# Four tiles normed at the start of the MLP behind a differential-attention mixer, instead of in its last head

### What is the reference?

```python
def rms_norm(x, g):
    xf = x.astype(jnp.float32)
    y = xf * lax.rsqrt(jnp.mean(xf * xf, axis=-1, keepdims=True) + EPS)
    return (y * g.astype(jnp.float32)).astype(x.dtype)

def sq_relu_mlp(h, w_up, w_down):                 # w_up 1024 x 4096, w_down 4096 x 1024
    return jnp.square(jax.nn.relu(h @ w_up)) @ w_down

for i in range(DEPTH):                            # DEPTH = 4
    h = rms_norm(x, norm_mix_g[i])
    # even i: o = diff_prompt / diff_sample (8 heads, two softmax maps each)
    # odd i:  o = swa_prompt / swa_sample
    x = x + o
    x = x + sq_relu_mlp(rms_norm(x, norm_mlp_g[i]), mlp_w_up[i], mlp_w_down[i])
return rms_norm(x, final_norm_g), ...
```

### What was edited?

Two places of the code that lays out ORDER. In mixer A, tiles 4 to 7 are no longer put down for norming when their sum is done, but put on the hold list, ahead of tiles 8 to 16. In the MLP behind it, one held tile of group 0 is put down for norming ahead of each of the first four up pieces (SQ 1.5, HN 3.5 and NT 4.8 us later by the list's own clock), and in the first quarter of group 0 all eight pieces of tokens 0 to 511 come before all eight of tokens 512 to 1023; before, the two took turns. The new order of these 16 pieces holds behind mixer A only. Tiles 8 to 16 are put down from the hold list as before, one every fourth piece.

```diff
@@ sum_half, mixer A @@
             t = item[3]
-            if t < 8:
+            if t < 4:
                 order.normalise(("M", self.li, 0), t)
+            elif t < 8:
+                order.hold.append((("M", self.li, 0), t))
             else:
                 order.hold.append((("M", self.li, 1), t))
@@ stage_M @@
         for fq in range(4):
-            for fcc in range(8):
-                for m, (m0, m1) in enumerate(MOV[tg]):
+            wide = [(fcc, m) for fcc in range(8) for m in range(len(MOV[tg]))]
+            if li % 2 == 0 and (tg, fq) == (0, 0):
+                wide.sort(key=lambda x: x[1])
+            if True:
+                for fcc, m in wide:
+                    m0, m1 = MOV[tg][m]
+                    if order.hold and order.hold[0][0] == ("M", li, 0):
+                        order.normalise(*order.hold.pop(0))
                     if fq == 0 and fcc == 0:
                         for t in range(m0 // 128, (m1 + 127) // 128):
                             order.need(("NT", ("M", li, tg), t))
```

### What did one profiled run look like?

The page is one execution under the profiler, slowest core; times in us unless marked ns, Lnnn a source line. Parts: engine busy times, 40 slices in busy tenths (PEclk is TensorE's granted clock), DMA queues, the critical chain, the costliest instruction groups (busy, mean ns, idle before and its releaser), DMA issues.

```text
span 3394.0 us, 73476 instructions; the slowest of 8 cores (3385.6 to 3394.0 us)
## 1 busy us (share of the span) xinstructions
PE 3202.3 (94%) x24063; PEld 1766.4 (52%) x24434; DVE 1773.0 (52%) x3415; ACT 1460.9 (43%) x2787; POOL 790.3 (23%) x1392
## 2 busy tenths in 40 slices
PE   5899997999998999999999999889999989999999
PEld 4666664444444554444457666544444455444444
DVE  5455666545346664354454655664444556534444
ACT  4566667313124762131247666652221267412212
POOL 2555544111110001111135555521111100011110
PEclk9999999999999999999999999999999999999999
DMA  7655454769365338483686556446675542755653
GB/s 165 95 83 91 79 82 65 91 79 119 52 92 78 43 52 112 57 117 52 88 109 96 82 82 93 75 72 82 93 92 80 74 63 40 99 70 92 108 79 91
DMA packets 565388, 285.53 MB, mean 84 GB/s; under 512 B 304378, under 2 KB 522468, under 8 KB 565028
## 3 DMA queue, kind: packets, MB, share of 16 engines
q0 software_dynamic: 275648, 173.24, 40.4%
q1 hardware_dynamic: 289380, 107.57, 16.5%
HBM read 360.10 MB, written 43.78 MB: 119 GB/s over the span
## 4 chain that ended last, share of the span: by engine, by line
PE 85%; issue 4%; DVE 4%; ACT 3%; DMA 3%; SPq 0%; POOL 0%; DVEq 0%; ACTq 0%; POOLq 0%
PE ps L1354 26%; PE ps L1387 25%; PE ps L1187 6%; PE ps L1142 6%; PE ps L1112 4%; PE ps L1337 3%; PE ps L1317 3%; PE ps L1159 3%; PE ps L1222 3%; PE ps L1268 2%; ACT ARENA L1493 1%; DVE ARENA L1690 1%; PE ps L1246 1%; DMA RING<-mlp_w_down 1%; PE ps L1281 1%
## 5 line engine op out<-in xcount | busy, mean ns | idle before, releaser
L1354 PE MATMUL ps<-HT,RING 128*128 128x512 bf16 (+1 forms) x5022 | 915.1, 341 | 6.7 <-issue 2.0
L1561 DVE TENSOR_TENSOR X<-ps,X 128x512 f32<-128x512 f32 x832 | 569.2, 689 | 638.4 <-PE ps L1387 461.5
L1387 PE MATMUL ps<-RING,ARENA 128*128 128x512 bf16 x4008 | 885.2, 379 | 6.9 <-DMA RING<-mlp_w_down 2.0
L1550 ACT ACTIVATE ARENA<-ps 128x512 f32<-128x512 f32 (+1 forms) x640 | 320.7, 522 | 1250.5 <-PE ps L1354 1238.6
L1354 PEld LDWEIGHTS ps<-HT,RING 128*128 128x128 bf16 x5120 | 431.2, 98 | 490.3 <-issue 7.0
L1387 PEld LDWEIGHTS ps<-RING,ARENA 128*128 128x128 bf16 x4096 | 399.6, 98 | 482.7 <-issue 5.0
L1830 DVE TENSOR_TENSOR ARENA<-ARENA 128x512 bf16<-128x512 f32 (+1 forms) x640 | 372.1, 599 | 526.6 <-ACT ARENA L1550 526.3
L1493 ACT ACTIVATE ARENA<-ps 128x1024 bf16<-128x1024 f32 (+2 forms) x608 | 554.2, 961 | 146.2 <-PE ps L1112 144.5
L1850 POOL DMA_DIRECT2D RING<-mlp_w_up x128 | 113.0, 885 | 1278.8 <-PE ps L1387 431.1
L1142 PE MATMUL ps<-ARENA 128*128 128x129 bf16 x4640 | 328.6, 220 | 18.7 <-DVE ARENA L1690 14.3
L1142 PEld LDWEIGHTS ps<-ARENA 128*128 128x128 bf16 x4640 | 287.6, 98 | 73.1 <-issue 40.8
(11 more groups left out here) (119 smaller groups left out, 2569.1 us busy)
## 6 DMA issues: line engine op xcount, KB each, us to landing
RING<-mlp_w_up POOLq DMA_DIRECT2D x128, 512.0 KB, 9.6
RING<-mlp_w_down POOLq DMA_DIRECT2D x128, 512.0 KB, 15.3
a_k_prompt<-ARENA SPq DMA_DIRECT2D x128, 128.0 KB, 2.0
a_v_prompt<-ARENA SPq DMA_DIRECT2D x128, 128.0 KB, 2.1
RING<-a_w_qkv POOLq DMA_DIRECT2D x48, 256.0 KB, 7.3
RING<-b_w_qkv POOLq DMA_DIRECT2D x18, 512.0 KB, 8.1
X<-x_prompt SPq DMA_DIRECT2D x16, 512.0 KB, 8.8
y_prompt<-ARENA SPq DMA_DIRECT2D x16, 512.0 KB, 2.7
```

The lines of the kernel that those rows point to most:

```text
L1354: m = pe.matmul(PS[bank][:, 0:m1 - m0], ring_w(w, 256)[:, c, (fcc % 2) * 128:(fcc % 2) * 128 + 128], hT_ap(c, m0, m1), start=(c == 0), sto ...
L1387: m = pe.matmul(PS[bank][0:R, :], AT_ap(fcc, lc, lc + R), ring_o(w, fcc % 2, dh), start=(fcc == 0), stop=(fcc == 7))
L1550: act.activation(out=rel_ap(relus % 3, m1 - m0), in_=PS[BANK[it]][:, 0:m1 - m0], func=AF.Relu).then_inc(a_relu.sem, a_relu.up(it[1:]))
L1561: return dve.tensor_tensor(X[0:R, t, dh * 512:dh * 512 + 512], PS[bank][0:R, :], X[0:R, t, dh * 512:dh * 512 + 512], ALU.add)
```

### How fast was the old version?

| | |
|---|---|
| timed runs, us | 3397.51, 3456.05, 3647.12 (median 3456.05) |
| profiled execution: its own time, us | 3395.05 |
| its span (slowest core), us | 3394.0 |
| cores, spans, us | 3385.6 to 3394.0 |
| TensorE matmul busy | 3202.3 us, 94% |
| VectorE busy | 1773.0 us, 52% |
| ScalarE busy | 1460.9 us, 43% |
| TensorE's share of the chain that ended last | 85% |
| L1354, "up" matmuls, busy | 915.1 us |
| L1387, "down" matmuls, busy | 885.2 us |
| L1450, squares for the norm, ScalarE, x153 | 157.4 us |
| load of an up weight / a down weight into the ring, issue to landing (median) | 9.6 us / 15.3 us |

### What was expected?

TensorE was taken to bound the whole program, but ScalarE to hold up mixer A's last head. Sum: 3395 - 7 (two A layers) + 2 (late weights and transposes) = 3390 us, expected between 3379 and 3403.

### What happened to the run time?

New time over old: 1.0036, so close to no change.

The change makes the kernel slower. The ratio of its time to that of the kernel before is 1.0036, with a 95% interval of 1.0025 to 1.0047, so 8 to 16 us more, against a forecast of 5 us less. The times lie between 3404.67 and 3413.10 us, those of before between 3393.45 and 3397.51 us. Some executions of every kernel here, but for one, ran with the cores of a die at a lower clock and took far longer; all ratios and ranges leave them out, and the medians over everything (3410.28 us, before 3426.78 us) can't be set against each other.

The account below looks back on a forecast made before the run.

Parts of the forecast that it names:

- TensorE waits for ScalarE in mixer A's last head: Mixer A's last head: exponentials and norms share ScalarE, attention waits for it, TensorE busy only 14.81 and 14.24 of 20 us.
- four norms less are worth 3.5 us there: Mixer A's last head: removing 6.9 us of ScalarE and 5.1 us of VectorE saves 3.5 us per A layer, ceiling 5.8.
- TensorE runs without a gap once the MLP has begun: MLP behind mixer A: TensorE runs piece after piece, ScalarE has time to spare; no separate cost charged for the norms' work.
- the transposes of tiles 6 and 7: MLP start: queued behind the last attention transpose, they end about 15 or 16 us in; ninth piece waits nil to two microseconds.
- the late down weights and the late transposes: MLP behind mixer A: down weights requested later and closer together, plus any transpose wait, charged 1 us per layer for both.
- The strongest way to the other side: MLPs behind mixer A: late down weights and late transposes each stop TensorE some 4 us per layer, about 3404 us; no chance given.

### Why was the prediction wrong?

The main cause is the ring of weights. The new order of the first sixteen up pieces uses each up weight in two pieces and then in two more, eight pieces later, so none of their slots comes free until ten pieces are done. Three down weights are then requested from 24 us into the MLP on, instead of from 8, within 4.3 us of each other instead of 15.6; on the slowest core they land 5.8, 14.3 and 16.6 us later, and the first down block waits for them. It takes up to 35.8 us instead of 27.6 in the first MLP behind mixer A and 35.4 us in the second. With these three loads replaced by tiny ones in both MLPs behind mixer A, the changed kernel ran at 0.9992 (0.9980 to 1.0004) of the time before, where the change whole stands at 1.0036 (1.0025 to 1.0047); with the new order alone, and no norm moved, it stood at 1.0030 (1.0017 to 1.0042).

Point by point:

- That TensorE waits for ScalarE in mixer A's last head, and that four norms less are worth 3.5 us there: the size was right. Over the eight cores the first MLP began at 578.8 us on average instead of 582.4, 3.6 us earlier. The reason given is not shown, and the trace points rather to VectorE. In the last 60 us before that MLP, on average over the cores, the waits of TensorE that VectorE ended last fell from 10.7 to 7.6 us, and those that ScalarE ended last from 5.2 to 4.9. The move took off 6.9 us of ScalarE and 5.1 us of VectorE. Both were nearly full there (from 550 to 560 us on core 2 of the kernel before, VectorE was busy for 9.8 us and ScalarE for 9.3), so ScalarE can have had a part. No run took the work off one of them alone.
- That TensorE runs without a gap once the MLP has begun, so that the norms are free there: wrong, and the second step that failed, a term put at nothing. The forecast looked at ScalarE's room alone. VectorE had little: four moved scalings of 1.28 us, and that of tile 8 right behind them, stood in the way of the additions that free the banks of the output sums. TensorE waited 2.6 to 3.0 us for them on every core, in each of the two MLPs, and the first up block grew from 31.1 to 34.5 us in the first MLP and to 34.7 us in the second. This took back the gain of the last head, so that even without the late loads the kernel only came out even. With the norms put back into the last head and the new order kept, the block was at 31.1 us again (31.3 in the second).
- That the transposes of tiles 6 and 7 end 15 or 16 us after the MLP's start, and the ninth piece waits for up to two microseconds: the trace lists no such wait, but by luck. On core 2 three transposes went ahead of the last one of the attention, and only that of tile 7 stood behind it; it landed at 598.6, 19.2 us after the start, and the ninth piece began at 598.81. That piece had itself been held up by 2.9 us of waits for VectorE. As an estimate from these figures, without them it would have been due near 596 and would have waited for the transpose instead. With the norms moved but the old order kept, the wait was in the open, 12.2 us for the second piece.
- That the late down weights and the late transposes cost 1 us in a layer together: this is the step that failed and cost most. The mechanism was named, and the price was taken far too low: the first down block alone grew by 2.5 to 8.2 us a layer over the cores, by 8.2 and 7.8 us on the core that the profile after is of. Two things were missed. Three loads issued within 4.3 us do not each land in the time that one takes (5.2 to 7.7 us in this stretch before): the last took 16.6 us. And a long wait costs more than its length, because the clock falls behind it.
- The strongest way to the other side, late down weights and late transposes at some 4 us each in both layers, gave 3404 us, 1 to 9 us below the times measured and just outside the range that was given. Its number was close in part by luck: the transposes showed no wait, the down weights cost up to twice as much, and VectorE's 3.4 us a layer were not in it.

The clock, in windows of the kernel after, core 2:

```profile
615.00:620.00 5.00, 0.00 (x0) 0.00 (x0) 1.01 (x2) 1.27 (x4) 0.52 (x1) 1.00 1.49 145
620.00:622.00 2.00, 1.46 (x4) 0.66 (x5) 0.00 (x0) 0.00 (x0) 0.00 (x0) 0.55 1.88 121
622.00:624.00 2.00, 1.93 (x5) 0.45 (x3) 0.00 (x0) 0.00 (x0) 0.00 (x0) 0.60 1.51 73
624.00:626.00 2.00, 1.42 (x6) 0.64 (x8) 0.62 (x2) 0.00 (x0) 0.00 (x0) 1.00 1.27 149
```

TensorE was idle for 5.6 us, came back at a granted clock of 0.55 to 0.60 for 4 us, mostly the lower of its two levels, 1.2 GHz, and was at 2.4 GHz from 624 us on. Matmuls of 379 ns took up to 635 ns there. Averaged over the window from 620 to 640 us the clock is 0.91, which is 20 x 0.09 = 1.8 us; with 6.2 us of waits that makes 8.0 of the 8.2 us. Not every core paid this: on cores 1, 5 and 7, whose longest single wait in the first down block was 1.6 to 2.2 us, the clock was granted whole from 612 to 628 us, and the block grew by no more than 0.5 us above its waits. The Trainium skill, page "TensorE: Matmul & The Clock Gate", section "HAM oscillation — how this bites in real kernels", describes this pattern: a wait for a load makes the array fall back to 1.2 GHz, so that the work behind the wait starts slow. The trace of core 2 agrees, with 635 against 379 ns.

### What carries over to other kernels?

Before a loop over blocks is turned round, ask when each weight is used for the last time, and not only when what it needs is ready: a buffer's slot comes free with its last reader, and in a ring the next weights start from there. Price a late load as one of several in a burst, and add the clock that a long wait costs; a wait of 5.6 us was worth some 7.4 here (5.6 plus the 1.8 us of clock). And work moved from a crowded engine to a stretch where it has room still passes through the other engines of that stretch: look at the pitch of each, not at the one relieved.

### What did the runs show of the hardware?

- In the first MLP of the kernel before, over the eight cores, loads of 512 KB written land in 5.2 to 5.6 us where the next goes out 6.9 us or more later, and in 6.5 to 7.7 us where it follows after 1.9 us. In the kernel with the change, where three go out within 4.3 us and two more behind them, the first takes 5.4 to 7.4, the second 9.8 to 14.3 and the third 11.5 to 16.6 us. In the kernel with the two up loads cut to 16 KB each, these small ones needed 2.9 to 13.0 us to land, the most on the core where the down loads were latest: behind a burst a small transfer can be late too. The Trainium skill, page "DMA: Bandwidth & Descriptors", section "Issuing engines are not separate DMA queues", says that all transfers end up on the same 16 DMA engines and interleave there, whichever engine started them. The trace agrees: on core 2 of the kernel with the change, transposes that the Sync queue issued before the burst landed in 3.0 to 3.1 us, and the one that it issued at 605.67, amid the loads that GpSimd had started, took 13.7 us.
- The cores differ in how much such a burst costs: the wait for down weights over the whole kernel with the change is 5.5 us on one core and 13.5 us on another, with the same program. Why they differ is not shown. The metric is the slowest core, so a burst is paid at its worst.
